# Two attention heads at a time, on halves of TensorE's rows and columns, in one mixer of a four-layer model

## The chip, the cores and the metric

The kernel runs on one core of one Trainium2 chip. The metric is the device time of one execution in microseconds. All tiles spoken of here are 128 partitions high and in 32-bit floats. TensorE runs the matrix products, VectorE (DVE) and ScalarE (ACT) the elementwise work, and SyncE issues the DMAs. A 32-bit matrix product stands in the trace as two MATMUL records with a LDWEIGHTS record each.

## What is computed

The program is one forward pass of two two-layer blocks over 512 tokens of width 1024. The third of the four layers mixes tokens with neighbourhood attention, which is what the change is about, and beside it with attention among 256 context tokens. Cut to that:

```python
NA_HEADS = 8; NA_HEAD_DIM = 64; GRID_W = 64       # 512 tokens = 8 rows of 64

def neighbourhood_attention(q, k, v, k_ctx, v_ctx, rel_bias):
    # per row r of the grid: its 64 queries against a window of keys and all 256 context keys
    s_nb = einsum('bqhd,bwkhd->bhqwk', qr, kb) * scale + bias
    s_nb = where(col_mask, s_nb, NEG_INF)
    s_cx = einsum('bqhd,bchd->bhqc', qr, k_ctx) * scale
    p = softmax(concatenate([s_nb, s_cx], axis=-1), axis=-1)
    return p_nb @ vb + p_cx @ v_ctx

def context_attention(q, k, v):                   # the 256 context tokens among themselves
    p = softmax(einsum('bqhd,bkhd->bhqk', q, k) * dh ** -0.5, axis=-1)
    return einsum('bhqk,bkhd->bqhd', p, v)

y = concatenate([a_out, b_out], axis=-1) @ w_out  # b_out: the neighbourhood attention
```

## The kernel before

The program is a row of stages. Each stage writes the instructions of all engines for itself, in an order fixed by its loops, and starts with a `join` that waits for the stages before. Inside a stage every engine takes its instructions strictly in the order written; semaphores are the only other order.

`ab_mixer` holds the stages in question. Queries `q` and keys `kk_` lie with the feature on the partitions, two heads of 64 features to a tile of 128 partitions. The stage `na_table` turns the bias rows with TensorE (line 2129) and adds the column mask on VectorE (line 2143). Ahead of that, VectorE makes two copies of the keys (lines 2135 to 2138): `k_even` with zeros in the odd heads' rows, and `kk_` with zeros in the even heads' rows. So a head's scores are a contraction over all 128 partitions in which the other head's half is zero.

The stage "na" is the function `attention` over 32 units, one per head and tile of 128 queries. A unit goes through these steps. TensorE makes the scores against 512 + 256 keys (lines 2177 and 2178) into two banks, double-buffered. VectorE adds the table (line 1234), copies the 256 context scores (line 1232) and finds the largest of each row (line 1240). ScalarE takes the exponential with its row sum (line 1278). TensorE turns the six 128x128 tiles (line 1196) into banks 4 and 5, and ScalarE copies them out (line 1266). TensorE multiplies with the values (line 1206: the turned weights are the stationary operand, the values 64 columns wide the moving one), and VectorE divides by the sum (lines 1247 and 1249).

The order by hand is: in step u, TensorE makes the scores of unit u, the transposes of unit u-2 and the value products of unit u-3. ScalarE makes the exponential of unit u and then the copies of unit u-2. VectorE makes table, copy and maximum of unit u and then the division of unit u-4. The stage "cx" is the same function over 16 units of 256 keys (line 2186). The result `O` has tokens on the partitions, and two stages `turn` (lines 1289 and 658) turn it back into `q` for the output projection.

## Time and profile before

| | us |
|---|---|
| median of 3 runs (3952.79 to 3963.22) | 3960.15 |
| the profiled execution, its own time | 3951.72 |
| its span | 3949.8 |
| stage `na_table`, from its first matrix product to the first score | 17.0 |
| stage "na", from its first score to the first score of "cx" | 126.7 |
| stage "cx", to the first product of `turn` | 28.2 |
| the two `turn` stages, to the next stage's first work | 4.7 |

A program of stages is read by stage: the table gives their lengths by the first and last instructions in them. Inside a stage the chain of waits says which step released which, and the groups by line give the mean duration of each kind of instruction. The granted clock of TensorE has two levels, 1.00 (2.4 GHz) and 0.50 (1.2 GHz).

### The profile page before, as it was taken

The page shows a single profiled execution, that of the slowest core. Times are in us where ns is not written, and L with a number is a line of the kernel's source. Part 1 is how long each engine was busy: PE and PEld are TensorE (multiplying, and loading weights), DVE is VectorE, ACT ScalarE, POOL GpSimd, SP SyncE. Part 2 cuts the span into 40 slices and gives each one's busy share as a digit, 9 for nine tenths or more (in the row PEclk, how much of TensorE's full clock was granted, in tenths as well). Part 3 has the DMA queues.
Part 4 walks back from the last instruction along what each step waited for, and adds up shares of the span by engine and source line. Part 5 has one row for each costly group of instructions (what it writes and reads, how often), then busy time and mean ns, then how long its engine had stood idle before and what let it go on. Part 6 is the DMA issues. An engine that isn't in the chain of part 4 may idle for free.

```text
span 3949.8 us, 39122 instructions
## 1 busy us (share of the span) xinstructions
PE 3479.6 (88%) x16420; PEld 2775.2 (70%) x16420; DVE 1604.3 (41%) x2194; ACT 1257.1 (32%) x1769; POOL 1.2 (0%) x6
## 2 busy tenths in 40 slices
PE   6886889999987888999879798799999789579998
PEld 5765767878765767887558576688878357457876
DVE  3743444442335344443451464422234642533233
ACT  3314433222344343222441243311122521232222
POOL 0000000000000000000000000000000000000000
PEclk9998999999999989999989899899999999579999
DMA  3211212322310222332541201122212712013332
GB/s 117 64 60 61 89 64 79 99 89 86 110 63 12 79 81 64 96 96 88 201 144 64 49 1 54 43 65 65 64 59 70 248 64 66 1 56 94 96 96 80
DMA packets 326959, 313.79 MB, mean 79 GB/s; under 512 B 22321, under 2 KB 250033, under 8 KB 326521
## 3 DMA queue, kind: packets, MB, share of 16 engines
q1 hardware_dynamic: 326208, 309.14, 25.2%
q8 instruction: 130, 2.13, 0.2%
q10 hardware_dynamic: 576, 2.16, 0.1%
q14 instruction: 45, 0.36, 0.0%
HBM read 309.06 MB, written 2.22 MB: 79 GB/s over the span
## 4 chain that ended last, share of the span: by engine, by line
PE 52%; DVE 7%; ACT 3%; issue 1%; DMA 1%; SPq 0%; DVEq 0%; ACTq 0%
PE ps L310 15%; PE ps L311 15%; PE ps L312 15%; DVE w_lo L268 2%; PE ps L1206 1%; PE ps L2323 1%; ACT w_hi L258 1%; DVE arena L616 1%; PE ps L2207 1%; PE ps L1196 1%; DVE hT_lo L628 1%; DVE stat L1240 0%; PE ps L1809 0%; PE ps L2129 0%; PE ps L645 0%
## 5 line engine op out<-in xcount | busy, mean ns | idle before, releaser
L268 DVE TENSOR_TENSOR w_lo<-raw,w_hi 128x1024 fp32r<-128x1024 f32 (+2 forms) x510 | 591.2, 1202 | 843.8 <-ACT w_hi L258 843.8
L310 PE MATMUL ps<-hT_hi,w_hi 128*128 128x512 f32 (+2 forms) x2320 | 843.1, 363 | 9.3 <-DVE hT_lo L628 6.0
L311 PE MATMUL ps<-hT_lo,w_hi 128*128 128x512 f32 (+2 forms) x2320 | 839.4, 362 | 0.0
L312 PE MATMUL ps<-hT_hi,w_lo 128*128 128x512 f32 (+2 forms) x2320 | 838.5, 361 | 0.0
L310 PE MATMUL ps<-w_hi,hT_hi 128*128 128x512 f32 (+1 forms) x1576 | 630.6, 400 | 122.1 <-DVE hT_lo L1039 47.8
L258 ACT CAST w_hi<-raw 128x1024 fp32r<-128x1024 f32 (+2 forms) x510 | 502.4, 1035 | 723.6 <-PE ps L312 702.6
L311 PE MATMUL ps<-w_lo,hT_hi 128*128 128x512 f32 (+1 forms) x1576 | 626.0, 397 | 0.0
L312 PE MATMUL ps<-w_hi,hT_lo 128*128 128x512 f32 (+1 forms) x1576 | 624.5, 396 | 0.0
L310 PEld LDWEIGHTS ps<-hT_hi,w_hi 128*128 128x128 f32 (+1 forms) x2320 | 437.7, 189 | 83.5 <-issue 12.0
L311 PEld LDWEIGHTS ps<-hT_lo,w_hi 128*128 128x128 f32 (+1 forms) x2320 | 437.8, 189 | 68.7 <-issue 1.4
L312 PEld LDWEIGHTS ps<-hT_hi,w_lo 128*128 128x128 f32 (+1 forms) x2320 | 437.4, 189 | 68.0
L310 PEld LDWEIGHTS ps<-w_hi,hT_hi 128*128 128x128 f32 (+1 forms) x1576 | 282.3, 179 | 227.5 <-issue 114.8
L312 PEld LDWEIGHTS ps<-w_hi,hT_lo 128*128 128x128 f32 (+1 forms) x1576 | 282.1, 179 | 85.8 <-issue 8.4
L311 PEld LDWEIGHTS ps<-w_lo,hT_hi 128*128 128x128 f32 (+1 forms) x1576 | 282.5, 179 | 78.5 <-issue 8.2
L2538 DVE TENSOR_TENSOR arena<-arena,ps 128x512 f32<-128x512 f32 x44 | 30.3, 688 | 456.3 <-ACT arena L2528 292.6
L2526 ACT ACTIVATE arena<-ps 128x512 f32<-128x512 f32 x44 | 26.4, 599 | 483.3 <-PE ps L312 483.3
L658 ACT COPY arena<-ps 128x512 f32<-128x512 f32 (+2 forms) x87 | 46.5, 546 | 397.8 <-PE ps L312 345.2
L310 PE MATMUL ps<-xT_hi,w_hi 128*128 128x512 f32 x320 | 138.1, 431 | 34.1 <-DVE arena L658 27.4
L645 PE MATMUL ps<-perms_sb,arena 128*128 128x128 f32 x400 | 71.4, 351 | 108.9 <-DVE arena L608 97.6
L645 PEld LDWEIGHTS ps<-perms_sb,arena 128*128 128x128 f32 x400 | 63.5, 186 | 117.5 <-DVE arena L608 101.2
L311 PE MATMUL ps<-xT_lo,w_hi 128*128 128x512 f32 x320 | 127.2, 397 | 0.0
L312 PE MATMUL ps<-xT_hi,w_lo 128*128 128x512 f32 x320 | 127.1, 397 | 0.0
(310 smaller groups left out, 3314.0 us busy)
## 6 DMA issues: line engine op xcount, KB each, us to landing
raw<-in_ffn_w_in SPq DMA_DIRECT2D x88, 512.0 KB, 5.1
raw<-in_ada_w SPq DMA_DIRECT2D x24, 1024.0 KB, 5.3
arena<-in_ada_w SPq DMA_DIRECT2D x24, 1024.0 KB, 5.5
raw<-in_ffn_w_gate SPq DMA_DIRECT2D x44, 512.0 KB, 4.0
raw<-in_ffn_w_up SPq DMA_DIRECT2D x44, 512.0 KB, 5.2
raw<-in_ffn_w_out SPq DMA_DIRECT2D x20, 1024.0 KB, 5.0
raw<-in_ffn_w_down SPq DMA_DIRECT2D x20, 1024.0 KB, 5.0
raw<-in_ev_w_in SPq DMA_DIRECT2D x16, 1024.0 KB, 5.4
```

The source lines that it names most:

```text
L258: act.copy(self.split_chunk(c)[0][:, half], self.raw_chunk(c)[:, half]).then_inc(self.split_hi, 1)
L268: ins = dve.tensor_tensor(lo[:, half], self.raw_chunk(c)[:, half], hi[:, half].bitcast(F32), ALU.subtract)
L310: pe.matmul(out, w[0], x[0], start=first, stop=False)
L311: pe.matmul(out, w[0], x[1], start=False, stop=False)
L312: return pe.matmul(out, w[1], x[0], start=False, stop=last)
L616: dve.tensor_scalar(junk[:, (g % 2) * BANK:(g % 2) * BANK + w], k.ps[:, g % 8, 0:w], scale(part, kk), shift(part, kk), ALU.mult, ALU.add). ...
L628: ins = dve.tensor_tensor(lo, junk[:, (g % 2) * BANK:(g % 2) * BANK + w], hi.bitcast(F32), ALU.subtract)
L645: last = pe.transpose(k.ps[:, g % 8, i * P:(i + 1) * P], xn[:, t, kk * P:(kk + 1) * P], k.ident)
L658: return eng.tensor_copy(dst, src) if who == "dve" else eng.copy(dst, src)
L1196: ins = pe.transpose(k.ps[:, 4 + c // 4, (c % 4) * P:(c % 4 + 1) * P], Pb[:, u % 3, c * P:(c + 1) * P], k.ident)
L1206: ins = pe.matmul(k.ps[:, 6 + u % 2, 0:width], PT[:, u % 2, kt, :], v_of(h, kt), start=kt == 0, stop=kt == nb(it) - 1)
L2207: ins = pe.matmul(bank, ft[:, t, g * P:(g + 1) * P], time[part][:, t, :], start=t == 0, stop=t == TX - 1)
```

## The change

A unit now is two heads and a tile of 128 queries: 16 units in "na", 8 in "cx", in a new function `attention_pairs`. The scores of head j read partitions 64j to 64j + 63 of queries and keys and nothing else, so the zeroed copies of the keys go. The value product has its operands swapped: the values, 64 columns, are stationary, the turned weights are the moving operand, and head j's result stands on partitions 64j to 64j + 63 of bank 6, with features on the partitions. It is written straight into `q`, so the `turn` stages go. The division needs the reciprocals along the columns: VectorE spreads them on a diagonal, a product with ones brings them into bank 7, ScalarE copies that out, and VectorE multiplies, once per pair of heads.

In "na" the twelve tiles of a unit are turned in three groups of four that take turns in banks 4 and 5. ScalarE copies groups 0 and 1, VectorE group 2. The 512-key scores of both heads have banks 0 and 1 and the 256-key scores banks 2 and 3, both single-buffered; ScalarE copies the latter into the row of logits. The core of the diff:

```diff
+def attention_pairs(k, name, units, wide, scores, table, v_of, out_of, bufs, end=0):
...
+    L, Pb, PT, diag, recips = bufs
+    sm = lambda what, u: k.stat[:, 16 + 16 * what + 2 * (u % 8):18 + 16 * what + 2 * (u % 8)]
+    n = len(units)
+    off, w = (SEQ, ALL) if wide else (0, SIDE)
+    nb = w // P
+    turns = 2 * nb // 4
...
+    both = lambda x, m: x.rearrange("p (h n) -> p h n", h=2)[:, :, 0:m]
+    xbanks = lambda u: k.ps[:, 2:4, 0:SIDE] if wide else k.ps[:, 2 * (u % 2):2 * (u % 2) + 2, 0:SIDE]
+    tbank = lambda u, g: k.ps[:, 4 + (turns * u + g) % 2, :]
+    copied = lambda u, g: s_ptd(u + 1) if g == 2 else s_pt(2 * u + g + 1 if wide else u + 1)
+    tile = lambda u, x: tbank(u, x // 4)[:, x % 4 * P:(x % 4 + 1) * P]
...
+        def score(u):
+            if wide:
+                if u:
+                    pe.wait_ge(*s_logits(u))
+                for j in range(2):
+                    ins = scores(pe, *units[u], j, k.ps[:, j, :], 0, SEQ)
+                if u:
+                    pe.wait_ge(*s_side(u))
+            elif u >= 2:
+                pe.wait_ge(*s_exp(2 * (u - 1)))
+            for j in range(2):
+                ins = scores(pe, *units[u], j, xbanks(u)[:, j], SEQ, ALL)
+            ins.then_inc(*s_scores.up(1))
...
+        def turn_tiles(u):
+            for g in range(turns):
+                pe.wait_ge(*s_exp(2 * u + 1 + (g > 0 or not wide)))
+                if turns * u + g >= 2:
+                    pe.wait_ge(*copied(*divmod(turns * u + g - 2, turns)))
+                for x in range(4 * g, 4 * g + 4):
+                    ins = pe.transpose(tile(u, x), Pb[:, u % 3, x * P:(x + 1) * P], k.ident)
+                ins.then_inc(*s_turned.up(1))
...
+        def mix(u):
+            p, it = units[u]
+            pe.wait_ge(*s_pt((turns - 1 if wide else 1) * (u + 1)))
+            if wide:
+                pe.wait_ge(*s_ptd(u + 1))
+            pe.wait_ge(*s_diag(u + 1))
+            if it == 0 and p:
+                pe.wait_ge(*s_out(p))
+            a = it * P
+            for kt in range(nb):
+                for j in range(2):
+                    pe.matmul(k.ps[64 * j:64 * j + 64, 6, a:a + P], v_of(2 * p + j, kt), PT[:, u % 2, j * nb + kt, :],
+                              start=kt == 0, stop=kt == nb - 1)
+            for j in range(2):
+                ins = pe.matmul(k.ps[64 * j:64 * j + 64, 7, a:a + P], k.ones[:, 0:64], diag[:, u % 3, j, :], start=True,
+                                stop=True)
+            ins.then_inc(*s_pv.up(1))
...
+        for u in range(n + 3):
+            if u < n:
+                score(u)
+            if 2 <= u <= n + 1:
+                turn_tiles(u - 2)
+            if u >= 3:
+                mix(u - 3)
...
+        def largest(u):
+            p, it = units[u]
+            dve.wait_ge(*s_scores(u + 1))
+            if wide:
+                if u >= 2:
+                    dve.wait_ge(*s_exp(2 * (u - 1)))
+                dve.tensor_tensor(both(L[:, u % 2], SEQ), k.ps[:, 0:2, :], table(p, it), ALU.add).then_inc(*s_logits.up(1))
+                dve.wait_ge(*s_logits(u + 1))
+                dve.wait_ge(*s_side(u + 1))
+                src = both(L[:, u % 2], w)
+            else:
+                src = xbanks(u)
+            dve.tensor_reduce(sm(0, u), src, AX.X, ALU.max, negate=True).then_inc(*s_negmax.up(1))
...
+        def weights(u):
+            dve.wait_ge(*s_exp(2 * u + 2))
+            dve.reciprocal(sm(2, u), sm(1, u)).then_inc(*s_recip.up(1))
+            dve.wait_ge(*s_recip(u + 1))
+            if u >= 3:
+                dve.wait_ge(*s_pv(u - 2))
+            dve.tensor_tensor(diag[:, u % 3], ap(k.ident, 0, [[0, 2], [1, P]]), ap(sm(2, u), 0, [[1, 2], [0, P]]),
+                              ALU.mult).then_inc(*s_diag.up(1))
...
+        def copy_pt(u):
+            dve.wait_ge(*s_turned(turns * (u + 1)))
+            if u >= 2:
+                dve.wait_ge(*s_pv(u - 1))
+            dve.tensor_copy(PT[:, u % 2, 8:12].rearrange("p a b -> p (a b)"), tbank(u, 2)).then_inc(*s_ptd.up(1))
+        def take_out(p):
+            dve.wait_ge(*s_recips(p + 1))
+            dve.tensor_tensor(out_of(p), k.ps[:, 6, 0:per * P], recips[:, p % 2, 0:per * P],
+                              ALU.mult).then_inc(*s_out.up(1))
...
+        for u in range(n + 4):
+            if u < n:
+                largest(u)
+            if u >= 4 and (u - 3) % per == 0:
+                take_out((u - 3) // per - 1)
+            if 1 <= u <= n:
+                weights(u - 1)
+            if wide and 2 <= u <= n + 1:
+                copy_pt(u - 2)
...
+        def copy_pt(u):
+            if u >= 2:
+                act.wait_ge(*s_pv(u - 1))
+            for g in range(turns - 1 if wide else 1):
+                act.wait_ge(*s_turned(turns * u + g + 1))
+                act.copy(PT[:, u % 2, 4 * g:4 * g + 4].rearrange("p a b -> p (a b)"), tbank(u, g)).then_inc(*s_pt.up(1))
+        for u in range(n + 4):
+            if u < n:
+                if wide:
+                    act.wait_ge(*s_scores(u + 1))
+                    if u >= 2:
+                        act.wait_ge(*s_negmax(u - 1))
+                    act.copy(both(L[:, u % 2], ALL)[:, :, SEQ:ALL], xbanks(u)).then_inc(*s_side.up(1))
+                act.wait_ge(*s_negmax(u + 1))
+                if u >= 3:
+                    act.wait_ge(*s_turned(turns * (u - 2)))
+                if u >= 8:
+                    act.wait_ge(*s_recip(u - 7))
+                for j in range(2):
+                    src = both(L[:, u % 2], ALL)[:, j] if wide else xbanks(u)[:, j]
+                    act.activation(Pb[:, u % 3, j * w:(j + 1) * w], src, ACT.Exp, bias=sm(0, u)[:, j:j + 1],
+                                   accum_out=sm(1, u)[:, j:j + 1]).then_inc(*s_exp.up(1))
+            if 2 <= u <= n + 1:
+                copy_pt(u - 2)
+            if u >= 4 and (u - 3) % per == 0:
+                p = (u - 3) // per - 1
+                act.wait_ge(*s_pv(per * (p + 1)))
+                if p >= 2:
+                    act.wait_ge(*s_out(p - 1))
+                act.copy(recips[:, p % 2, 0:per * P], k.ps[:, 7, 0:per * P]).then_inc(*s_recips.up(1))
...
-        dve.memset(k_even[64:P], 0.0)
-        dve.tensor_copy(k_even[0:64], kk_[0:64]).then_inc(*s_keys.up(1))
-        dve.wait_ge(*s_keys(1))
-        dve.memset(kk_[0:64], 0.0).then_inc(*s_keys.up(1))
         dve.wait_ge(*s_mask(16))
...
-    k_even, hankel = H(4, ALL), H(HEADS8, WIN * GRID_W)
+    hankel = H(HEADS8, WIN * GRID_W)
...
-    table, cmask = A(HEADS8, WIN, GRID_W), A(GRID_W)
-    na_table(k, table, cmask, hankel, kk_, k_even)
-    H.at = 4 * ALL
-    PT, L, Pb, O = H(2, TALL, P), H(2, ALL), H(3, ALL), H(TALL, 512)
-    keys = lambda h: k_even if h % 2 == 0 else kk_
-
-    def scores(pe, h, it, banks):
-        qq = q[:, h // 2, it * P:(it + 1) * P]
-        pe.matmul(banks[0], qq, keys(h)[:, h // 2, 0:SEQ], start=True, stop=True)
-        return pe.matmul(banks[1][:, 0:SIDE], qq, keys(h)[:, h // 2, SEQ:ALL], start=True, stop=True)
-
-    attention(k, "na", [(h, it) for h in range(8) for it in range(TX)], lambda it: ALL, scores,
-              lambda h, it, a, b: table[:, h, 6 - 2 * it:14 - 2 * it, :] if a == 0 else None,
-              lambda h, kt: v[:, kt, h * 64:(h + 1) * 64], 64,
-              lambda h, it: O[:, it, h * 64:(h + 1) * 64], (L, Pb, PT))
-
-    def ctx_scores(pe, h, it, banks):
-        return pe.matmul(banks[0][:, 0:SIDE], q[:, h // 2, SEQ + it * P:SEQ + (it + 1) * P],
-                         keys(h)[:, h // 2, SEQ:ALL], start=True, stop=True)
-
...
-    attention(k, "cx", [(h, it) for h in range(8) for it in range(TS)], lambda it: SIDE, ctx_scores, None,
-              lambda h, kt: v[:, TX + kt, h * 64:(h + 1) * 64], 64,
-              lambda h, it: O[:, TX + it, h * 64:(h + 1) * 64], (L, Pb, PT), end=W["mix_out0"])
-    turn(k, "na_turn", O, 4, TX, lambda m: q[:, m, 0:SEQ])
-    turn(k, "cx_turn", O[:, TX:TALL], 4, TS, lambda m: q[:, m, SEQ:ALL])
+    table, cmask, diag = A(HEADS8, WIN, GRID_W), A(GRID_W), A(3, 2, P)
+    na_table(k, table, cmask, hankel)
+    H.at = 0
+    L, Pb, PT, recips = H(2, 2 * ALL), H(3, 2 * ALL), H(2, 2 * TALL, P), H(2, SEQ)
+    def scores(first):
+        def one(pe, p, it, j, bank, a, b):
+            r = slice(64 * j, 64 * j + 64)
+            return pe.matmul(bank, q[r, p, first + it * P:first + (it + 1) * P], kk_[r, p, a:b], start=True, stop=True)
+        return one
+    attention_pairs(k, "na", [(p, it) for p in range(4) for it in range(TX)], True, scores(0),
+                    lambda p, it: table[:, 2 * p:2 * p + 2, 6 - 2 * it:14 - 2 * it, :].rearrange("p h j c -> p h (j c)"),
+                    lambda h, kt: v[:, kt, h * 64:(h + 1) * 64], lambda p: q[:, p, 0:SEQ], (L, Pb, PT, diag, recips))
+    attention_pairs(k, "cx", [(p, it) for p in range(4) for it in range(TS)], False, scores(SEQ), None,
+                    lambda h, kt: v[:, TX + kt, h * 64:(h + 1) * 64], lambda p: q[:, p, SEQ:ALL], (L, Pb, PT, diag, recips),
+                    end=W["mix_out0"])
```

The order on TensorE in a step of "na" before (scores, transposes, value products; `perms_sb` is the identity, `scratch_sb` the softmax's buffers, `arena` queries, keys and values):

```order
L2177 MATMUL ps<-arena 128x512 [waits dve_logits]
L2178 MATMUL ps<-arena 128x256
L1196 MATMUL ps<-perms_sb,scratch_sb 128x128 [waits act_pt,act_exp]
L1196 MATMUL ps<-perms_sb,scratch_sb 128x128 x5
L1206 MATMUL ps<-arena,scratch_sb 128x64 [waits dve_out,act_pt]
L1206 MATMUL ps<-arena,scratch_sb 128x64 x5
```

And in the same place now, behind the scores of step u: three groups of transposes (line 1332) of unit u-2, value products (1346) and reciprocals (1349) of unit u-3, and the first scores (2331) of step u+1:

```order
L1332 MATMUL ps<-perms_sb,scratch_sb 128x128 [waits act_pt,act_exp]
L1332 MATMUL ps<-perms_sb,scratch_sb 128x128 x3
L1332 MATMUL ps<-perms_sb,scratch_sb 128x128 [waits dve_pt_dve,act_exp]
L1332 MATMUL ps<-perms_sb,scratch_sb 128x128 x3
L1332 MATMUL ps<-perms_sb,scratch_sb 128x128 [waits act_pt,act_exp]
L1332 MATMUL ps<-perms_sb,scratch_sb 128x128 x3
L1346 MATMUL ps<-scratch_sb,arena 64x128 [waits dve_diag,dve_pt_dve,act_pt]
L1346 MATMUL ps<-scratch_sb,arena 64x128 x11
L1349 MATMUL ps<-arena,ones_sb 64x128 x2
L2331 MATMUL ps<-arena 128x512 [waits dve_logits]
```

The transposes, one wait before, now have three, and the third `act_pt` is the copy of group 0 of the same unit.

ScalarE in two steps of "na" before (exponential of unit u, copies of unit u-2):

```order
L1278 ACTIVATE scratch_sb,stat<-scratch_sb,stat 128x768 [waits dve_recip,pe_transposed,dve_negmax]
L1266 COPY scratch_sb<-ps 128x512 [waits pe_pv,pe_transposed]
L1266 COPY scratch_sb<-ps 128x256
L1278 ACTIVATE scratch_sb,stat<-scratch_sb,stat 128x768 [waits dve_recip,pe_transposed,dve_negmax]
L1266 COPY scratch_sb<-ps 128x512 [waits pe_pv,pe_transposed]
L1266 COPY scratch_sb<-ps 128x256
```

ScalarE in one step of "na" now (context scores and two exponentials of unit u, copies of groups 0 and 1 of unit u-2):

```order
L1422 COPY scratch_sb<-ps 128x2x256 [waits dve_negmax,pe_scores]
L1430 ACTIVATE scratch_sb,stat<-scratch_sb,stat 128x768 [waits pe_transposed,dve_negmax]
L1430 ACTIVATE scratch_sb,stat<-scratch_sb,stat 128x768
L1414 COPY scratch_sb<-ps 128x512 [waits pe_transposed,pe_pv]
L1414 COPY scratch_sb<-ps 128x512 [waits pe_transposed]
```

The copies stand behind the exponentials as before; there are two exponentials ahead of them now.

## Rows read from the trace of the kernel before

**Rows 1.** The page's first line.
```profile
span 3949.8 us, 39122 instructions
```
**Rows 2.** Windows: table, neighbourhood, context, turn; busy us, (instructions), granted clock (1.00 = 2.4 GHz).
```profile
2234.20:2251.20 17.00, 15.15 (x32) 7.10 (x33) 15.43 (x19) 0.00 (x0) 0.00 (x0) 0.84 0.02 3
2251.20:2377.90 126.70, 111.83 (x705) 86.87 (x705) 74.66 (x160) 57.13 (x128) 0.00 (x0) 0.97 0.00 1
2377.90:2406.10 28.20, 20.47 (x128) 15.19 (x128) 18.85 (x64) 14.09 (x48) 0.00 (x0) 1.00 0.00 1
2406.10:2410.80 4.70, 3.00 (x24) 2.59 (x24) 2.23 (x4) 1.92 (x4) 0.00 (x0) 1.00 0.00 0
```
**Rows 3.** Chain that ended last, neighbourhood stage: start us, us, what.
```profile
2301.13 0.85 PE ps L1196 x6
2301.97 1.29 PE ps L1206 x12
2303.26 0.91 PE ps L2177 x2
2304.18 0.45 PE ps L2178 x2
...
2304.64 0.69 DVE scratch_sb L1234
...
2305.70 0.96 DVE stat L1240
...
2307.72 0.75 ACT scratch_sb L1266 x2
2308.47 0.14 issue
```
**Rows 4.** Timeline of ACT there: one exponential, and the copy behind it.
```profile
2302.50 0.94 ACT L1278 ACTIVATE scratch_sb<-scratch_sb,stat 128x768 f32<-128x768 f32 x1 [1.51 <-DVE stat L1240]
...
2303.43 0.84 ACT L1266 COPY scratch_sb<-ps 128x512 f32<-128x512 f32 x2
```
**Rows 5.** Groups by line and shape, both attention stages: xcount | busy us, mean ns | idle before.
```profile
L1240 DVE TENSOR_REDUCE stat<-scratch_sb 128x1 f32<-128x768 f32 x32 | 30.5, 953 | 1.1
...
L1234 DVE TENSOR_TENSOR scratch_sb<-ps,arena 128x512 f32<-128x512 f32 x32 | 22.1, 691 | 44.2 <-PE ps L2178 44.2
...
L1266 ACT COPY scratch_sb<-ps 128x512 f32<-128x512 f32 x32 | 18.1, 567 | 2.6 <-PE ps L1196 2.6
...
L1240 DVE TENSOR_REDUCE stat<-scratch_sb 128x1 f32<-128x256 f32 x16 | 6.7, 420 | 0.5
```
**Rows 6.** Timeline of TensorE in other stages: contractions over 64 rows.
```profile
140.81 1.16 PE L1505 MATMUL ps<-arena 64*128 64x128 f32 x14
...
3407.81 3.78 PE L2310 MATMUL ps<-scratch_sb 64*128 64x128 f32 x16
```
**Rows 7.** Windows of TensorE alone: busy us, (instructions), granted clock, DMA share, GB/s.
```profile
2222.50:2223.00 0.50, 0.13 (x1) 0.50 1.36 214
2226.00:2226.50 0.50, 0.50 (x5) 0.89 1.35 214
2258.00:2258.50 0.50, 0.08 (x1) 1.00 0.00 0
2260.00:2260.50 0.50, 0.00 (x0) 0.75 0.00 0
2267.00:2267.50 0.50, 0.50 (x6) 0.93 0.00 0
3414.00:3418.00 4.00, 4.00 (x18) 0.50 0.00 0
```
**Rows 8.** Timeline: one unit's value products right after the fall of the clock.
```profile
2261.89 2.66 PE L1206 MATMUL ps<-arena,scratch_sb 128*128 128x64 f32 x12
```
**Rows 9.** Table stage: VectorE's additions (timeline); DMA issues, KB, us to landing.
```profile
2242.50 8.52 DVE L2143 TENSOR_TENSOR arena<-ps,arena 128x448 f32<-128x448 f32 x16
...
arena<-in_colmask SPq DMA_DIRECT2D x1, 32.0 KB, 3.6
```

More of the change, by code:

```diff
@@ L1281, in _ @@
                 copy_pt(u - 2)
+def attention_pairs(k, name, units, wide, scores, table, v_of, out_of, bufs, end=0):
[5 more added lines that the diff above has]
+    turns = 2 * nb // 4
+    per = max(it for _, it in units) + 1
+    s_scores, s_side, s_logits, s_negmax, s_exp, s_recip, s_diag, s_turned, s_pt, s_ptd, s_pv, s_recips, s_out = stage_sems(
+        k, name, "pe:scores", "act:side", "dve:logits", "dve:negmax", "act:exp", "dve:recip", "dve:diag", "pe:transposed",
+        "act:pt", "dve:pt_dve", "pe:pv", "act:recips", "dve:out")
+    block = k.block
+    both = lambda x, m: x.rearrange("p (h n) -> p h n", h=2)[:, :, 0:m]
[3 more added lines that the diff above has]
+    tile = lambda u, x: tbank(u, x // 4)[:, x % 4 * P:(x % 4 + 1) * P]
+    @block.sync
+    def _(sp):
+        k.stream(sp, end)
+    @block.tensor
+    def _(pe):
+        k.join(pe, "pe", "dve", "act", "pool")
+        def score(u):
[43 more added lines that the diff above has]
+                mix(u - 3)
+    @block.vector
+    def _(dve):
+        def largest(u):
[37 more added lines that the diff above has]
+                copy_pt(u - 2)
+    @block.scalar
+    def _(act):
+        def copy_pt(u):
[28 more added lines that the diff above has]
+                act.copy(recips[:, p % 2, 0:per * P], k.ps[:, 7, 0:per * P]).then_inc(*s_recips.up(1))
@@ L2102, in na_rows, with na_table @@
             for h in range(HEADS8) for b in range(2)]
-def na_table(k, table, cmask, hankel, kk_, k_even):
+def na_table(k, table, cmask, hankel):
     w = WIN * GRID_W
-    s_mask, s_flipped, s_added, s_keys = stage_sems(k, "na_table", "dma:mask", "pe:flipped", "dve:added", "dve:keys")
+    s_mask, s_flipped, s_added = stage_sems(k, "na_table", "dma:mask", "pe:flipped", "dve:added")
     block = k.block
```

## The prediction

> **What bounds the kernel now.** I read the stages first [rows 2]. Four are touched: the table (17.0 us), the neighbourhood stage (126.7), the context stage (28.2), the turn (4.7). Nothing else in the 3949.8 us [rows 1] changes. In the neighbourhood stage TensorE is busy 111.8 of 126.7 us at a granted clock of 0.97, but the chain [rows 3] shows that its work is not simply queued: one round goes transposes 0.85, value products 1.29, scores 0.91 + 0.45, then VectorE, then ScalarE, and from the end of ScalarE's copy at 2308.47 back, 0.14 later, to the transposes. A round takes 2308.61 - 2301.13 = 7.48 us and covers two units, that is two heads; the other unit's TensorE work runs in its shadow. The loop closes because TensorE's transposes wait for a copy that stands on ScalarE behind the exponential of the newest unit.
>
> **The loop after the change.** The order shows the same knot, drawn tighter. In step u TensorE issues the scores of u and groups 0 and 1 of the transposes of u-2; group 2 needs bank 4 or 5 back, so it waits for ScalarE's copy of group 0 of u-2. That copy stands behind both exponentials of u, they wait for the maximum of u, that for the scores of u. Behind group 2 in TensorE's queue stand the value products of u-3 and the scores of u+1. So nothing of the next round can start: scores, table, maximum, two exponentials, copy, group 2, value products, scores are one closed chain, once per pair of heads. Its links:
> - Table addition over 2 x 512: VectorE's cost grows by (953 - 420) / 512 = 1.04 ns an element [rows 5], so 0.69 + 512 x 1.04 ns = 1.22. ScalarE's copy of the context scores runs beside it.
> - Maximum over 2 x 768: 0.95 + 768 x 1.04 ns = 1.75.
> - Two exponentials: 2303.43 - 2302.50 = 0.93 from one to what follows [rows 4], 1.86.
> - Copy of group 0: 0.57 [rows 5]; handoffs 0.14 + three of 0.02: 0.2.
> - Group 2: four of the six transposes of 0.85 [rows 3]: 0.6.
> - Value products: 24 + 4 records. A record stands 1.29 / 12 = 0.1075 from the next [rows 3]; one after the other that is 3.0. If the two column halves work side by side, the second record of one head runs beside the first of the other: 15 x 0.1075 = 1.6.
> - Scores of two heads: 2 x (0.91 + 0.45) = 2.7 one after the other, 1.8 if overlapped in the same way, 1.36 if wholly side by side.
>
> Does TensorE overlap halves? No row has halves of the columns at full height, but two have contractions over 64 rows [rows 6]: line 1505 changes halves from product to product and needs 1.16 us for 14 records at full clock, where one by one they would need 14 x 0.1075 = 1.5 and overlapped 8 x 0.1075 = 0.86 plus a start of about 0.2. Line 2310 stays on one half, and needs 3.78 / 16 = 0.236 at half clock, not overlapped. I take the overlap: 1.6 and 1.8. The page "TensorE: Matmul & The Clock Gate" of the Trainium skill (Part 3: Packing small matmuls) speaks against it for the value products: a weight load overlaps running products only where the row groups differ, and here both heads use all rows. By its load time (64 columns, some 53 ns, an estimate) each record would pay its load, 28 x 53 ns = 1.5 us on top of 3.0; the rows before, all rows in every record and 0.1075 apart, leave no room for an unhidden load of 128 columns, so the trace does not bear it out.
>
> The sum is 1.22 + 1.75 + 1.86 + 0.57 + 0.2 + 0.6 + 1.6 + 1.8 = 9.6 us per pair against 7.48 before. Each of VectorE's and ScalarE's instructions has become twice as long, and all are in the chain, where before half of them were in the shadow.
>
> **The clock.** From the last transposes of group 1 to the copy TensorE has nothing: 1.22 + 1.75 + 1.86 + 0.57 + 0.2 less the 0.9 of groups 0 and 1 is about 4.7 us. In the trace it fell in a gap half as long: work ended at 2258.1, the clock fell near 2260.25, work began at 2260.6 and the clock was back at 2267.0, 6.5 us later; in another place work began at 2222.9 and it was back at 2226.0, 3.1 later [rows 7]. At half clock twelve value products took 2.66 [rows 8] against 1.29. TensorE's links (0.6 + 1.6 + 1.8 = 4.0) would take 8.0 at half clock. With the middle of the two returns, 4.8 us at half clock, half of that is lost: + 2.4, the round 12.0. Bounds: 9.6 if it never falls, 13.6 if it never comes back; at 3414 TensorE was busy without a gap on 64-row products and stayed at 0.50 [rows 7].
>
> **The neighbourhood stage.** Until the first group 2 VectorE does three tables and maxima in a row: 1.8 + 3 x (1.22 + 1.75 + 0.04) + 0.55 for the first reciprocals + 1.86 + 0.57 + 0.14, 14 us. Then 13 rounds of 12.0. In three steps (the first of a new pair of heads) the value products also wait until the last pair's result is taken out: a second copy 0.57, the copy of the reciprocals 0.57, a product on VectorE 0.69, less the 0.6 of group 2 and some overlap, 1.5 each, 4.5. The end (two sets of transposes, four value products, copies, the last result) about 14. Together 14 + 156 + 4.5 + 14 = 188.5: **+62** on 126.7. With 9.6 a round it is 157 (+30), with 13.6 it is 209 (+83).
>
> **The other parts.** The context stage has one group of transposes per unit and its bank was used two units ago, so no such loop; but every second step waits for the result of the last pair: a maximum over 512 (0.42 + 256 x 1.04 ns = 0.69 [rows 5]), two exponentials of 256 (about half of 0.93 each), copies of 0.57 and, half as wide, about 0.35, a product of about 0.45, in all some 3.2 us with handoffs, of which TensorE is idle all but one set of transposes. Its own work per pair is 3 x 0.225 for the scores, 0.6, and 7 x 0.1075 = 0.75 for the products, 2.0. Two pairs are then 3.2 + 4.0 less the 0.6 = 6.6 us, eight pairs with three such waits and the start and end about 26, with gaps of 2.6 us in which the clock can fall [rows 7]; I take 29, **+1**, bounds -2.5 and +12 (all of TensorE's 16 us at half clock, less the cover). The table stage: VectorE's first addition starts at 2242.5 [rows 9] behind three passes over the keys; without them it starts when the mask has landed, 3.6 us after the stage's start at 2234.2, at 2237.8 or a little later: **-4.6**; the bounds are this and nothing, should the bias products be late. The turn goes: **-4.7**. Diagonal and reciprocals on VectorE (0.55 a pair) lie while TensorE and ScalarE work: nothing; VectorE has about 4.4 us of work in a round of 12.
>
> **Sum.** 62 + 1 - 4.6 - 4.7 = +53.7. On the profiled execution's 3951.7 that gives 4005; this execution lies 8.4 below the median 3960.15, so the median should come to about 4013.
>
> **Rivals.**
> - The clock holds: 9.6 a round. Against it: it fell in a gap half as long [rows 7]. +30 - 2 - 9.3 = +19, 3979; with scores wholly side by side 9.1 a round and +12, 3972.
> - The halves do not overlap, so the change does not do what it says: value products 3.0, scores 2.7, the round 11.9 at full clock, with the clock's share 14.3: +96 in this stage, +7 in context, 4054; if the clock never returned 18.2 a round, some 4110. For it: no row has column halves. Against: line 1505.
> - Faster: TensorE is not held by the copy of group 0, and the busiest engine sets the pace, VectorE with 1.22 + 1.75 + 0.55 + 0.69 + 0.17 = 4.4 a pair. Then 14 + 13 x 4.4 + 13 = 84, -43, in all -54: 3906. It turns on one place, ScalarE's copy of group 0 running ahead of the exponentials; the order puts it behind. From 8.2 us a round down the change would gain (14 + 13 x 8.2 + 17.5 = 138 against 126.7 + 11.3).
>
> **How the numbers follow.** Forecast 0.60, clock holds 0.15, no overlap 0.17, faster 0.08. A measurement of this kernel tells 0.3% (12 us) from no change. Slower by more takes in forecast, no overlap and most of the clock case: 0.83; within 0.3%: 0.09, from wholly side by side at full clock; faster 0.08. The range leaves out the faster case and the upper part of no overlap: 3968 to 4060.
>
> **What would show it.** In the neighbourhood stage of the changed kernel each third group of transposes (line 1332) should wait on ScalarE's line 1414, TensorE should be idle 4 to 5 us a round, rounds should be 12 us apart, and the granted clock should show 0.50 after each gap. Value products (line 1346 and 1349) should take 1.6 at full clock. VectorE's additions in the table stage should start near 2238, and there should be no turn. The prediction is wrong if rounds come under 8 us, or if the transposes start ahead of the exponentials.

## The result, and the profile after

| | kernel before | changed kernel |
|---|---|---|
| median, same chip, four runs each | 3956.47 us (3951.86 to 3963.22) | 4009.60 us (4006.67 to 4011.06) |
| profiled execution, its own time | 3951.72 us | 4009.15 us |
| table, from its first matrix product to the first score | 17.0 us | 15.8 us |
| neighbourhood | 126.7 us | 182.85 us |
| context | 28.2 us | 32.85 us |
| the turn | 4.7 us | none |

The ratio is 1.0130, with a 95% interval of 1.0115 to 1.0145: slower by 1.3%. 4013 us were forecast.

The stages of the profiled execution (windows: start and end, length, then busy us and number of instructions of PE, PEld, DVE, ACT and POOL, granted clock, DMA share, GB/s), behind the page's first line. The rows are table, neighbourhood and context; [rows 2] are theirs of before:

```profile
span 4007.3 us, 39098 instructions
...
2237.30:2253.10 15.80, 14.92 (x32) 7.09 (x33) 9.90 (x16) 0.00 (x0) 0.00 (x0) 0.83 0.01 3
2253.10:2435.95 182.85, 108.37 (x768) 79.19 (x769) 68.95 (x84) 57.89 (x116) 0.00 (x0) 0.79 0.00 1
2435.95:2468.80 32.85, 23.81 (x160) 16.39 (x160) 11.20 (x28) 13.26 (x44) 0.00 (x0) 0.69 0.00 0
```

In neighbourhood TensorE is busy for 108.4 us, about as long as before, though at a clock of 0.79 in place of 0.97; VectorE and ScalarE have not more work either (68.95 for 74.66 and 57.89 for 57.13). What is new is idle time, 55 to 62 us more on each of the three engines. One round of the chain that ended last (start, length, what) shows how; [rows 3] has a round of before:

```profile
2301.45 1.08 PE ps L1332 x4
2302.53 2.76 PE ps L1346 x24
2305.29 0.43 PE ps L1349 x4
2305.72 2.44 PE ps L2331 x8
...
2308.18 1.24 DVE scratch_sb L1369
...
2309.44 1.76 DVE stat L1375
...
2312.07 1.10 ACT scratch_sb L1430 x3
2313.17 0.48 ACT scratch_sb L1414
```

The third group of transposes, value products, scores, table, maximum, exponentials, copy, and the next third group at 2313.78: one chain, without a second one in its shadow. ScalarE's timeline of the same round shows the knot. The copy of the turned groups (line 1414) is the last of its row, behind both exponentials (line 1430):

```profile
2311.23 0.93 ACT L1430 ACTIVATE scratch_sb<-scratch_sb,stat 128x768 f32<-128x768 f32 x1 [2.46 <-DVE stat L1375]
...
2312.16 0.92 ACT L1430 ACTIVATE scratch_sb<-scratch_sb,stat 128x768 f32<-128x768 f32 x1
...
2313.08 1.05 ACT L1414 COPY scratch_sb<-ps 128x512 f32<-128x512 f32 x2
```

TensorE's timeline has the wait at its other end: two groups of transposes, 4.63 us of nothing, the third group, and the value products at half speed:

```profile
2308.06 1.09 PE L1332 MATMUL ps<-perms_sb,scratch_sb 128*128 128x128 f32 x8
2313.78 0.63 PE L1332 MATMUL ps<-perms_sb,scratch_sb 128*128 128x128 f32 x4 [4.63 <-ACT scratch_sb L1414]
2314.34 2.83 PE L1346 MATMUL ps<-scratch_sb,arena 128*64 128x128 f32 x24
```

That half speed is the granted clock (TensorE alone: busy, instructions, clock). In this round it stands at 1.00 through the idle stretch, is at 0.50 from about 2314.4, when the engine works again, and is back at 1.00 at 2317.7.:

```profile
2309.00:2313.50 4.50, 0.15 (x2) 1.00 0.00 0
2314.50:2317.50 3.00, 3.00 (x28) 0.50 0.02 5
2318.00:2320.00 2.00, 2.00 (x16) 1.00 0.00 0
```

Of the fourteen third groups that wait like this, ten find the clock down already: they take 1.0 to 1.1 us, as at 2301.45 above, where the other four take 0.6.

The groups by line and shape, over both attentions, give the links (count, busy us, mean ns, idle time ahead and what ended it):

```profile
L1332 PE MATMUL ps<-perms_sb,scratch_sb 128*128 128x128 f32 x224 | 41.0, 328 | 67.3 <-ACT scratch_sb L1414 67.3
...
L1375 DVE TENSOR_REDUCE stat<-scratch_sb 128x2 f32<-128x1536 f32 x16 | 28.0, 1753 | 2.8 <-ACT scratch_sb L1422 2.3
...
L1369 DVE TENSOR_TENSOR scratch_sb<-ps,arena 128x1024 f32<-128x1024 f32 x16 | 19.6, 1223 | 55.4 <-PE ps L2331 55.4
```

67.3 us of idle TensorE ahead of line 1332, all ended by line 1414, are more than the 56 us that the stage has lost.

The stages add up to 56.15 + 4.65 - 1.2 - 4.7 = +54.9 of the 57.4 between the two profiled executions. The rest, 2.5, is near the 3.1 by which the table began later: its first product stood at 2234.23 before and 2237.34 after. That is scatter: in kernels with nothing altered up to there it stood anywhere from 2233.6 to 2240.3.

### The profile page after: what moved, and what is told of

Same layout as the page of the kernel before. It is cut to its first block, busy times and chain, and to the rows that moved or that the text cites. A ratio compares the mean times of both kernels' runs of the same rounds, so it can differ in the third digit from the quotient of the medians.

```text
span 4007.3 us, 39098 instructions
## 1 busy us (share of the span) xinstructions
PE 3479.8 (87%) x16492; PEld 2769.7 (69%) x16492; DVE 1582.6 (39%) x2075; ACT 1252.7 (31%) x1749; POOL 1.2 (0%) x6
## 4 chain that ended last, share of the span: by engine, by line
PE 52%; DVE 7%; ACT 4%; issue 1%; DMA 1%; SPq 0%; DVEq 0%; ACTq 0%
PE ps L310 15%; PE ps L311 15%; PE ps L312 15%; DVE w_lo L268 2%; PE ps L1346 1%; PE ps L2331 1%; PE ps L2470 1%; DVE stat L1375 1%; ACT w_hi L258 1%; PE ps L2354 1%; DVE arena L616 1%; PE ps L645 1%; ACT scratch_sb L1430 1%; PE ps L1332 1%; DVE hT_lo L628 0%
## 5 line engine op out<-in xcount | busy, mean ns | idle before, releaser
L311 PEld LDWEIGHTS ps<-w_lo,hT_hi 128*128 128x128 f32 (+1 forms) x1576 | 282.8, 179 | 78.8 <-issue 12.5
L2685 DVE TENSOR_TENSOR arena<-arena,ps 128x512 f32<-128x512 f32 x44 | 30.3, 688 | 456.3 <-ACT arena L2675 292.5
```

The source lines that it names most:

```text
L311: pe.matmul(out, w[0], x[1], start=False, stop=False)
```

## The experiments

**Theory A** is the prediction's: the loop closes because TensorE's third group of transposes waits for ScalarE's copy of the first, and this copy stands behind the exponentials of the newest pair; the clock's loss follows from the gap. **Theory B**: the halves of rows and columns and the clock make TensorE's own work the bound. **Theory C**: the doubled instructions of VectorE and ScalarE are the bound, wherever they stand.

### The copies ahead of the exponentials

The changed kernel with one block of ScalarE's program in another place, in neighbourhood alone:

```diff
                     act.copy(both(L[:, u % 2], ALL)[:, :, SEQ:ALL], xbanks(u)).then_inc(*s_side.up(1))
+                if wide and u >= 2:
+                    copy_pt(u - 2)
                 act.wait_ge(*s_negmax(u + 1))
...
-            if 2 <= u <= n + 1:
+            if 2 <= u <= n + 1 and not (wide and u < n):
                 copy_pt(u - 2)
```

> One edit against the changed kernel, neighbourhood attention alone: ScalarE copies the two turned groups of pair u-2 before the two exponentials of pair u instead of after them; no instruction is added or removed. Theory A (the loop closes through ScalarE: TensorE's third group waits for a copy that stands behind the newest pair's exponentials): the 4.63 us of idle TensorE in each round goes, the round falls from 11.6 to the sum of TensorE's or VectorE's own work, 5.3 to 5.6 us, neighbourhood from 182.9 to about 97 us, the clock there rises above 0.9, and the whole falls to about 3925 us, below the kernel before too. Theory B (the column and row halves on TensorE and its clock are themselves the cost): the round stays at 9 us or more and the whole above 3970. Theory C (the doubled VectorE and ScalarE instructions are the bound): no less than the sum of the pair's own links on one engine, and the whole stays within 10 us of the changed kernel.

Measured: 3934.0 us against 3952.06 of before on the same chip, ratio 0.9951 (0.9935 to 0.9968). TensorE's timeline of a whole round, then the start of a pair of heads, then the windows of neighbourhood and context:

```profile
2285.37 1.56 PE L2333 MATMUL ps<-arena 64*128 64x512 f32 x8
2286.86 1.09 PE L1332 MATMUL ps<-perms_sb,scratch_sb 128*128 128x128 f32 x8
2288.34 0.63 PE L1332 MATMUL ps<-perms_sb,scratch_sb 128*128 128x128 f32 x4 [0.39 <-ACT scratch_sb L1414]
2288.89 1.53 PE L1346 MATMUL ps<-scratch_sb,arena 128*64 128x128 f32 x24
2290.26 0.39 PE L1349 MATMUL ps<-arena,ones_sb 128*64 128x128 f32 x4
2290.57 1.56 PE L2333 MATMUL ps<-arena 64*128 64x512 f32 x8
...
2298.51 2.83 PE L1346 MATMUL ps<-scratch_sb,arena 128*64 128x128 f32 x24 [4.34 <-DVE arena L1394]
```

```profile
2256.05:2367.90 111.85, 86.03 (x768) 62.10 (x769) 67.97 (x84) 59.48 (x116) 0.00 (x0) 0.89 0.00 1
2367.90:2393.65 25.75, 16.27 (x160) 11.07 (x160) 11.20 (x28) 13.19 (x44) 0.00 (x0) 1.00 0.00 1
```

The gap of 4.63 is one of 0.39, the round 5.20 where it was 11.6 on average. B and C fall: a round of the same instructions on the same halves takes less than half of the time. The whole came 9 us above what A gave and the stage 15 above its 97, because A had not named what is late next: at the start of a pair of heads the value products wait 4.34 us for the take-out (line 1394, VectorE's product that divides a finished pair and writes it into `q`), whose own copy on ScalarE stands behind the exponentials too.

### Work in the gap

The changed kernel with eight matrix products of 256 columns, whose result nobody reads, ahead of the third group's wait:

```diff
+                if wide and g == 2 and u + 2 < n:
+                    pe.wait_ge(*s_logits(u + 3))
+                    for x in range(8):
+                        pe.matmul(k.ps[:, 0, 0:SIDE], k.ident, k.X[:, 0, 0:SIDE], start=True, stop=True)
                 if turns * u + g >= 2:
                     pe.wait_ge(*copied(*divmod(turns * u + g - 2, turns)))
```

> Against the changed kernel, eight matmuls of 256 columns whose result nobody reads (into the bank that the table addition has just left) stand ahead of TensorE's wait for the third group in neighbourhood attention; they begin when the table addition of the newest pair has ended, so they fall into the 4.6 us gap and keep TensorE busy there. Work is added, none taken away. Theory A with the clock as a term of its own: the clock in neighbourhood goes from 0.78 towards 1.00 and the round from 11.6 to about 9.6 us, the whole to about 3984 us. If the clock is no term (the wait through ScalarE alone sets the round): round unchanged at 11.6. Theory B (TensorE's own work is the bound): the round gets longer by the 3.6 us of the added matmuls, the whole about 4060 us.

Measured: 3975.01 us, 35 below the changed kernel with more work in it. The wait is still there, now 0.45 behind the added work; the clock is 1.00 in the whole stage; rounds are 9.39:

```profile
2284.76 1.56 PE L2335 MATMUL ps<-arena 64*128 64x512 f32 x8
...
2287.74 3.69 PE L1332 MATMUL ps<-X,perms_sb 128*128 128x256 f32 x16 [0.40 <-DVE scratch_sb L1373]
2291.88 0.66 PE L1336 MATMUL ps<-perms_sb,scratch_sb 128*128 128x128 f32 x4 [0.45 <-ACT scratch_sb L1418]
...
2294.15 1.56 PE L2335 MATMUL ps<-arena 64*128 64x512 f32 x8
```

```profile
2249.65:2402.20 152.55, 129.77 (x992) 97.08 (x992) 68.96 (x84) 57.83 (x116) 0.00 (x0) 1.00 0.00 1
```

So the closed loop alone takes 9.39 a pair, 9.45 as a mean with the take-outs in it, and the clock the other 2.2 of the 11.6. The stage gets 30.3 us back.

### Links taken out one at a time

TensorE's value products stand between the second and the third group, not behind the third:

```diff
             if 2 <= u <= n + 1:
-                turn_tiles(u - 2)
+                turn_tiles(u - 2, range(min(turns, 2)))
             if u >= 3:
                 mix(u - 3)
+            if 2 <= u <= n + 1:
+                turn_tiles(u - 2, range(2, turns))
```

> Against the changed kernel, TensorE's 28 value-product records of pair u-3 stand between the second and the third group of pair u-2 in neighbourhood attention, not behind the third. The same instructions, no edit on another engine. Theory A: they move into the gap of 4.63 us in which TensorE waits, so they leave the closed loop: the round falls from 11.6 to 8.5 to 9.5 us, the gap left is 2 to 3 us, the clock rises as the gap shrinks, and the whole comes to about 3970 to 3980 us. Theory B (TensorE's own sum is the bound): no change, within 5 us of the changed kernel.

Measured: 3979.24 us; rounds without a take-out 7.8 to 9.0 us, the gap 2.1 to 2.95, neighbourhood 151.85 us. Some rounds go further than A's 8.5; those at the start of a pair of heads, 12.5 and 13.9, give part of it back. A gap, and the stage:

```profile
2304.02 0.63 PE L1332 MATMUL ps<-perms_sb,scratch_sb 128*128 128x128 f32 x4 [2.95 <-ACT scratch_sb L1416]
```

```profile
2254.15:2406.00 151.85, 93.28 (x768) 65.74 (x769) 69.25 (x84) 58.03 (x116) 0.00 (x0) 0.85 0.00 1
```

The other link was the maximum, over half of the logits:

```diff
-                src = both(L[:, u % 2], w)
+                src = both(L[:, u % 2], w // 2)
```

> Against the changed kernel, VectorE's maximum in neighbourhood attention runs over the first 384 logits of each head and not all 768; half of the maximum's work is left out (the exponentials are shifted by another number, the sums follow it). Theory A (the maximum is a link of the closed loop): its 1.75 us fall to about 0.95, each round is 0.8 us shorter, the whole about 11 us below the changed kernel, up to 15 if the shorter gap also gives back some clock. Theory B (TensorE's own work sets the round): no change within 4 us.

Measured: 3996.15 us, 13.5 below the changed kernel. The maximum takes 0.953 us in place of 1.753, the gap is 3.83 where it was 4.63, the plain rounds 10.3, and neighbourhood is 13.75 us shorter:

```profile
2297.04 0.63 PE L1332 MATMUL ps<-perms_sb,scratch_sb 128*128 128x128 f32 x4 [3.83 <-ACT scratch_sb L1414]
```

```profile
2253.50:2422.60 169.10, 106.42 (x768) 76.89 (x769) 56.26 (x84) 57.95 (x116) 0.00 (x0) 0.79 0.00 1
```

0.80 in 16 units is 12.8: what VectorE saves reaches the end, as in a closed chain.

### The half rows alone

The kernel before, one head at a time, with scores over the head's own 64 rows, and the copies of the keys gone from the table stage:

```diff
-        qq = q[:, h // 2, it * P:(it + 1) * P]
-        pe.matmul(banks[0], qq, keys(h)[:, h // 2, 0:SEQ], start=True, stop=True)
+        r = slice(64 * (h % 2), 64 * (h % 2) + 64)
+        qq = q[r, h // 2, it * P:(it + 1) * P]
+        pe.matmul(banks[0], qq, kk_[r, h // 2, 0:SEQ], start=True, stop=True)
```

> Against the kernel before, one part of the change alone: the scores of a head run over its own 64 rows of queries and keys instead of all 128 with the other head's rows zeroed, and the two copies and two fills of VectorE that made the zeroed keys are gone; the attention is the old one otherwise, one head at a time. If the half rows are no cost by themselves (a matmul takes its columns' time whatever its rows): neighbourhood stays at 126.7 and context at 28.2 us, each within 3, the table stage loses about 1 us since its flips on TensorE take 14.9 us of it, and the whole is within 5 us of the kernel before. If row halves cost time for themselves (theory B): neighbourhood grows by 10 us or more.

Measured: 4058.97 us, 107 above the kernel before and 49 above the changed kernel. Neighbourhood grew by 86.7 us, as theory B's line has it (10 or more), but not for B's reason. The window of neighbourhood, and one of TensorE alone over most of it:

```profile
2251.50:2464.85 213.35, 209.73 (x704) 155.64 (x705) 74.67 (x160) 56.89 (x128) 0.00 (x0) 0.52 0.00 0
```

```profile
2267.50:2464.50 197.00, 196.56 (x658) 0.50 0.00 1
```

No product costs more than in the kernel before at the same clock (a unit's value products take 2.66 us in both [rows 8]); but the clock fell behind the idle stretch at 2258.6 to 2260.9, where it fell before as well [rows 7], and where it had come back by 2267.3 it now stayed at 0.50 for 197 us, with TensorE busy in 196.56 of them. Then TensorE is the bound, 6.79 us a head. Two readings: half-row products are too little to keep the clock up (theory D), or enough to keep it and not to bring it back (theory E). The table stage, 16.1 us, loses 0.9 as expected.

To tell D from E, eight products of 512 columns over all 128 rows stand once ahead of the ninth head's scores:

```diff
+            if name == "na" and u == 8:
+                for _ in range(8):
+                    pe.matmul(sbank(u, 0), k.ident, k.X[:, 0, 0:SEQ], start=True, stop=True)
             scores(pe, h, it, [sbank(u, 0), sbank(u, 1)]).then_inc(*s_scores.up(1))
```

> Against the run with scores over half the rows alone (old attention, one head at a time), one edit: ahead of the ninth head's scores stand eight matmuls of 512 columns over all 128 rows whose result nobody reads. In that run the clock fell to 0.50 after an idle stretch of 2.31 us and never came back, although TensorE worked without a gap at 6.79 us a head. Theory D (half-row scores count for less in what keeps the clock up): the clock comes back with the eight matmuls and falls again to 0.50 within a few heads, with no idle time ahead of the fall; the whole stays near 4059 us. Theory E (the half rows are enough to hold the clock once it is up, and only could not bring it back): it stays at 1.00 from there, the heads behind take 3.5 to 4.2 us, and the whole falls by 55 to 75 us to about 3985 to 4005.

Measured: 3998.59 us, 60 below the run without them. TensorE ahead of the eight products, in them, behind them, and behind the next idle stretch (1.45 us, at the end of neighbourhood):

```profile
2267.50:2295.45 27.95, 27.95 (x94) 0.50 0.00 1
2295.45:2304.80 9.35, 9.35 (x17) 0.74 0.00 0
2304.80:2396.00 91.20, 86.16 (x528) 1.00 0.00 1
2400.00:2450.00 50.00, 47.77 (x167) 0.50 0.00 1
```

The run fits E: the same mix of products stood 28 us at 0.50 and, behind the eight products, 91 us at 1.00, busy nearly all the while; which of the two depended on the level at which they began. Behind the next idle stretch the clock fell again, and the last window, most of it the context stage with its own half-row scores, stood at 0.50. The kernel before was idle for 1.16 us at that place and stayed at 1.00, so whether half rows also let the clock fall sooner is open. That the half rows are what keeps the clock from coming back rests on the comparison with the kernel before, which differs in nothing else there and came back, with one traced execution of each. Why they do so no run here shows, nor whether they delay the returns in the changed kernel's rounds, which have half rows too.

### The order put right in both forms

What the first experiment left late was put right as well: in both attentions ScalarE's copies stand ahead of the exponentials, the take-out and its copy ahead of the newest unit's work, the value products between the second and third group where no take-out is waited for. The heart of the diff against the changed kernel, ScalarE first, then VectorE:

```diff
+            if u >= 4 and (u - 3) % per == 0:
+                p = (u - 3) // per - 1
...
+                act.copy(recips[:, p % 2, 0:per * P], k.ps[:, 7, 0:per * P]).then_inc(*s_recips.up(1))
             if u < n:
...
+                if u >= 2:
+                    copy_pt(u - 2)
                 act.wait_ge(*s_negmax(u + 1))
...
             if u >= 4 and (u - 3) % per == 0:
                 take_out((u - 3) // per - 1)
+            if u < n:
+                largest(u)
```

> Against the changed kernel, the edit of the copies (ScalarE copies turned groups before the newest exponentials, here in both attentions) and, beyond it, what the copies' run showed to be late next: the take-out of a finished pair of heads. ScalarE copies the reciprocal sums and VectorE takes the pair out before the newest unit's work instead of behind it, and TensorE puts the value products between the second and the third group except in the round that waits for a take-out. Same instructions. Theory A: rounds stay at 5.2 us, the three take-out rounds fall from 11.1 to about 6 us, the drain behind the last score from 22 to about 13 us, neighbourhood from 111.8 to about 93 us, context from 25.7 to about 22 us, and the whole from 3934 to about 3912 us. Rival: the take-out is late for the value products themselves and not for its place in the order, then the three rounds stay above 9 us and the whole above 3925 us.

Measured: 3903.99 us against 3953.26 of before on the same chip, ratio 0.9871 (0.9855 to 0.9888). TensorE over a round, and the windows of the two attentions:

```profile
2280.08 1.56 PE L2336 MATMUL ps<-arena 64*128 64x512 f32 x8
2281.57 1.09 PE L1332 MATMUL ps<-perms_sb,scratch_sb 128*128 128x128 f32 x8
2282.60 1.53 PE L1346 MATMUL ps<-scratch_sb,arena 128*64 128x128 f32 x24
2283.96 0.39 PE L1349 MATMUL ps<-arena,ones_sb 128*64 128x128 f32 x4
2284.28 0.66 PE L1332 MATMUL ps<-perms_sb,scratch_sb 128*128 128x128 f32 x4
2284.86 1.56 PE L2336 MATMUL ps<-arena 64*128 64x512 f32 x8
```

```profile
2251.65:2342.80 91.15, 78.97 (x768) 56.60 (x768) 67.80 (x84) 57.27 (x116) 0.00 (x0) 0.98 0.01 1
2342.80:2362.65 19.85, 16.20 (x160) 11.10 (x160) 11.20 (x28) 13.53 (x44) 0.00 (x0) 1.00 0.00 1
```

TensorE now works back to back, 4.78 us a pair of heads, 5.65 with a take-out: the two-head form, with another order and the same instructions, is 106 us faster than the changed kernel and 49 faster than the kernel before.

Is that the halves' gain, or the order's? The same edit of the copies in the kernel before answers it:

```diff
         for u in range(n + 2):
+            if u >= 2:
+                copy_pt(u - 2)
             if u < n:
...
-            if u >= 2:
-                copy_pt(u - 2)
```

> The same edit of ScalarE's order in the kernel before: the copies of head u-2's turned exponentials stand ahead of the exponential of head u, in both attentions; nothing else. Theory A says that the old loop was closed at the same place, but that little could be had there: TensorE was busy 111.8 of 126.7 us, and its own links for two heads are 2 x (0.85 + 1.29 + 0.91 + 0.45) = 7.0 us against the round of 7.48, so the round comes to 7.0, neighbourhood to about 119 us, the whole to 6 to 10 us below the kernel before (about 3945). Then the two-head form with copies first (4.78 us for two heads in the last run) owes its gain to the halves side by side. Rival: the gain of that last run is the order alone, then the old form with the same order comes near it, below 3920 us.

Measured: 3908.26 us, ratio 0.9884 (0.9864 to 0.9904). That fits the rival, and the expectation's ground was wrong: the function serves three more attention stages of the program, and the edit reached them all; the table stage begins 22 us earlier than before. So it was run again with the edit confined to the two stages (a test of the stage's name ahead of both places):

> The run before this one changed the order of ScalarE in a function that three more stages of the program use, so its 44 us are not the two stages' alone: in its trace neighbourhood took 107.9 us and context 23.3, together 23.7 less than before, and about 22 us came from stages ahead of them. This run has the edit in neighbourhood and context alone. Theory A (the two-head form with copies first gains from the halves as well as from the order): neighbourhood 108 us, context 23 us, the whole about 24 us below the kernel before, near 3929, and so about 25 us above the two-head form with copies first (3904). Rival (the order alone is the gain): at or below 3910.

Measured: 3928.78 us, ratio 0.9925 (0.9911 to 0.9939). Neighbourhood and context:

```profile
2251.70:2359.55 107.85, 106.08 (x704) 86.59 (x704) 74.52 (x160) 60.07 (x128) 0.00 (x0) 1.00 0.00 1
2359.55:2382.80 23.25, 21.00 (x131) 16.66 (x132) 18.73 (x64) 14.53 (x48) 0.00 (x0) 1.00 0.00 1
```

Here too TensorE works back to back, 3.29 us a head. So both count. The order alone brings 18.85 + 4.95 = 23.8 us in these stages. Behind it the two-head form brings another 25.7: from the table's first product to the first projection product behind the attentions there are 158.9 us here (2234.72 to 2393.62) and 133.2 in the two-head form with the order (2235.85 to 2369.07). In the order in which it was written, the same form cost 53. The gain needs the whole of the new order: with the copies alone moved ahead, in the first experiment, the two-head form took 111.85 us in neighbourhood, 4 more than the one-head form here. With the new order in all five attention stages:

> The two-head form with copies first in neighbourhood and context, and the same order of ScalarE in the three other stages that use the one-head form. If the two gains stand side by side: 3904 less the 22 us of the other stages, about 3882, faster than the kernel before by 1.8%.

Measured: 3883.32 us, ratio 0.9809 (0.9794 to 0.9824). The gains stand side by side.

## Why the prediction was right, step by step

4013 were forecast, 4009.6 came, by the mechanism that was named. In the steps:

- **The loop**: right. The third group waits on line 1414 with 4.63 us of idle TensorE in each plain round (forecast 4.7). The sum at full clock was 9.6; the loop measured 9.39 with the clock held. VectorE's and ScalarE's links were right to 0.02 (1.23, 1.75, 1.85 from the first exponential to the copy). Value products took 1.68 (2288.89 to 2290.57, forecast 1.6), scores 1.49, not 1.8: the row halves lie nearly wholly side by side, close to the lower bound of 1.36.
- **The overlap of the column halves**, against the rule of the Trainium skill (page "TensorE: Matmul & The Clock Gate", Part 3: Packing small matmuls) that a weight load overlaps only products of another row group: 28 records of all rows in 1.68 us are 0.060 a record where [rows 3] have 0.1075. The trace does not bear the rule out here, and the rival built on serial halves (4054) falls with it. The 0.1075 was not quite the right measure, for those records move 64 columns and the new ones 128; the scores of [rows 3], two records of 512 columns in 0.91 us, give 0.114 for 128 columns, and the new records take half of that.
- **The clock**: +2.4 forecast, 2.2 measured. It fell in or just behind each of the gaps and came back in each round, as forecast; the mean of 0.79 means that it stood at 0.50 for some 42% of the stage.
- **The neighbourhood stage**: +62 forecast, +56.2 measured. The start took 15.8 (forecast 14), the end 16.25 (14), the 13 rounds together 150.8 (160.5 with the take-outs): the mean round of 11.6, take-outs within it, is below 12.0, and the waits for the take-out were 0.6 to 1.04 us, not 1.5. Errors of both signs, the larger one in the rounds.
- **The context stage**: +1 forecast, +4.65 measured, inside the bounds. The term that was too small is the clock: gaps of 2.56 us ahead of the value products were forecast (2.6) and came, but the clock stood at 0.69. The same code takes 25.75 us at 1.00 in the run with the copies first (where it is not touched), near the 26 from which the forecast started.
- **The table**: -4.6 forecast, -1.2 measured. This step failed. VectorE's additions did begin earlier, at 2240.63, 3.3 us behind the first product, when the mask had landed; then they waited for TensorE. Its products alone take 14.92 of the 15.8 us, partly at half clock. [rows 2] showed that as well: 15.15 of 17.0 us busy on TensorE. The prediction read the start of the additions [rows 9] and not which engine ends the stage.

VectorE's timeline in the table stage shows the step from the one wait to the other:

```profile
2240.63 1.16 DVE L2297 TENSOR_TENSOR arena<-ps,arena 128x448 f32<-128x448 f32 x2 [3.50 <-DMA arena<-in_colmask]
2242.19 0.62 DVE L2297 TENSOR_TENSOR arena<-ps,arena 128x448 f32<-128x448 f32 x1 [0.40 <-PE ps L2287]
```

- **The turn**: -4.7, as forecast.

So +53.7 and +54.9 lie close partly because +6 too much in neighbourhood stands against 3.4 and 3.7 too little elsewhere. The rival on the other side gave 3906 if ScalarE's copy ran ahead of the exponentials. With the copies alone moved, in neighbourhood, 3934 was measured; the 3904 took the take-outs and the value products as well. That it lands so near is luck: neighbourhood took 91.15 us where the rival had 84, context 19.85 where it had 26, and the pace is TensorE's, 4.78, not VectorE's 4.4.

## What to carry to other kernels

Where engines take their instructions in order, look in each round for the instruction that frees a buffer, and for what stands ahead of it in its engine's row: a short copy behind the newest unit's long instructions ties the newest unit to the oldest, and batching then lengthens the chain rather than the throughput. Here the batched form cost 53 us with that copy last. With the copy first it was 18 faster than the kernel before, and with the take-outs and value products put right too it beat the one-head form in its own better order by 26. Before an earlier start is booked as a gain, read which engine ends the stage.

## What the runs showed of the hardware

- Attention with scores over 64 of the 128 rows, one head at a time, kept a granted clock of 1.00 for 91 us (TensorE busy in 86.2) and stayed at 0.50 for 197 us (busy in 196.6), in one run each; after an idle stretch of 2.5 us the same attention with scores over all 128 rows came back to 1.00 in 6.5 us [rows 7], with 64 rows not at all until eight full products were put in. It cost 107 us in a kernel with less work in it. The page "TensorE: Matmul & The Clock Gate" of the Trainium skill (Part 1: The HAM clock gate) says that activity releases the lower clock; these 197 us of a busy engine at 0.50 don't agree with that as it stands.
- Products whose result nobody reads made the changed kernel 35 us faster, since they kept the clock at 1.00 in a gap that another engine set.
- Two heads' products on halves of the columns run at 0.060 us a record, on halves of the rows at 1.49 us for eight records, which with all rows and one head after the other take 2.7.
